# The compression of keys and values between the column blocks of the odd projections, and the bias table in the first stage

**Profiler page.** One profiled execution on the slowest core, in us unless ns is written; L12 is line 12 of the kernel. 1 busy time (PEld: TensorE's weight loads), 2 busy tenths in 40 slices (PEclk: granted clock), 3 DMA queues, 4 the chain that ended last, 5 costly groups with the idle time before them and its releaser, 6 DMA issues. The chain is left out here.

```text
span 2527.4 us, 31793 instructions
## 1 busy us (share of the span) xinstructions
PE 2244.6 (89%) x13520; PEld 1636.1 (65%) x13520; DVE 788.5 (31%) x1616; ACT 474.6 (19%) x838; POOL 202.9 (8%) x171
## 2 busy tenths in 40 slices
PE   8899978999997898899988989989988888898883
PEld 6788867888884677778874446555555555555551
DVE  7453156243310787444252231111111111111102
ACT  3222214231220444232211030000000000000001
POOL 0710000000000000650000010000000000000001
PEclk9999989999996999999999999999999999999997
DMA  9443112332315000435153447999999999999996
GB/s 283 173 133 100 51 44 101 108 126 73 120 50 155 15 22 14 168 124 171 54 120 140 167 158 314 425 426 427 425 426 426 425 426 426 426 426 426 427 427 250
DMA packets 141650, 581.43 MB, mean 230 GB/s; under 512 B 27682, under 2 KB 50326, under 8 KB 107670
## 3 DMA queue, kind: packets, MB, share of 16 engines
q1 hardware_dynamic: 127219, 428.32, 45.1%
q0 software_dynamic: 13136, 146.84, 14.1%
q10 hardware_dynamic: 1152, 4.19, 0.4%
HBM read 541.50 MB, written 37.63 MB: 229 GB/s over the span
## 5 line engine op out<-in xcount | busy, mean ns | idle before, releaser
L470 PE MATMUL ps<-w_parts,u_parts 128*128 128x512 f32 (+3 forms) x2016 | 425.7, 372 | 13.5 <-DVE u_parts L645 6.8
L2722 PE MATMUL ps<-mem,mem_u 128*64 128x256 f32 x2880 | 345.6, 394 | 76.3 <-DMA mem<-in_expert_w_up 70.4
L470 PEld LDWEIGHTS ps<-w_parts,u_parts 128*128 128x128 f32 x2016 | 362.9, 189 | 71.7 <-DVE u_parts L645 8.0
L2722 PEld LDWEIGHTS ps<-mem,mem_u 128*64 128x64 f32 x2880 | 225.3, 141 | 200.6 <-issue 108.4
L437 DVE TENSOR_TENSOR w_parts<-w_raw,w_parts 128x2048 fp32r<-128x2048 f32 (+3 forms) x76 | 171.7, 2260 | 392.9 <-ACT w_parts L432 392.9
L2807 DVE TENSOR_TENSOR mem_c<-mem_c,ps 128x256 f32<-128x256 f32 x64 | 26.9, 421 | 744.4 <-issue 652.4
L432 ACT CAST w_parts<-w_raw 128x2048 fp32r<-128x2048 f32 (+3 forms) x76 | 135.0, 1776 | 468.6 <-PE ps L470 194.3
L468 PE MATMUL ps<-u_parts,w_parts 128*128 128x512 f32 x768 | 175.3, 389 | 0.0
L1419 PE MATMUL ps<-w_parts,u_parts 128*128 128x512 f32 x768 | 175.2, 390 | 0.0
L2722 PE MATMUL ps<-mem_u 128*64 128x256 f32 x1216 | 147.4, 398 | 30.7 <-DMA mem_u<-in_expert_w_up 27.7
L2735 PE MATMUL ps<-mem,mem_c 128*64 128x512 f32 x736 | 166.2, 593 | 4.2 <-DMA mem<-in_expert_w_down 3.7
(11 more groups left out here) (374 smaller groups left out, 2225.8 us busy)
## 6 DMA issues: line engine op xcount, KB each, us to landing
mem<-in_expert_w_down SPq DMA_DIRECT2D x46, 2048.0 KB, 35.5
mem<-in_expert_w_up SPq DMA_DIRECT2D x45, 2048.0 KB, 36.3
mem<-in_expert_w_gate POOLq DMA_DIRECT2D x43, 2048.0 KB, 14.0
mem_u<-in_expert_w_up SPq DMA_DIRECT2D x19, 2048.0 KB, 36.2
mem_u<-in_expert_w_down SPq DMA_DIRECT2D x18, 2048.0 KB, 35.4
mem_u<-in_expert_w_gate POOLq DMA_DIRECT2D x18, 2048.0 KB, 13.8
w_raw<-in_od_w_in SPq DMA_DIRECT2D x18, 1024.0 KB, 5.0
ypad<-mem_u SPq DMA_DIRECT2D x128, 128.0 KB, 34.1
```

The lines of the kernel that those rows point to most:

```text
L470: mm = pe.matmul(out, u[:, x, ku, g.t * P:(g.t + 1) * P], w[y][:, kk, :], start=first, stop=last)
L2722: mm = pe.matmul(ps[SLOTS * h:SLOTS * (h + 1), bank, 0:256], x[:, kk, :], w[:, kk, 256 * h:256 * (h + 1)], start=kk == 0, stop=kk == KD - 1)
```

**Old kernel.**

| what | value |
|---|---|
| time, median of three runs | 2525.85 us (2521.52 to 2526.89) |
| span of the profiled execution | 2527.4 us |
| granted clock of TensorE, mean | 0.964 |
| TensorE (PE) busy | 2244.6 us, 89% of the span |
| VectorE (DVE) busy | 788.5 us, 31% |
| ScalarE (ACT) busy | 474.6 us, 19% |
| GpSimd (POOL) busy | 202.9 us, 8% |
| DMA | 581.43 MB, mean 230 GB/s over the span |

**Task.**

```python
def odd_layer(h, mem_n, g, w_in, cmp_pe, cmp_w1, cmp_b1, cmp_w2, w_mem_kv, w_out, rel_bias):
    u = rmsnorm(h, g)
    q, kc, vc, ks, vs, kw, vw, gl, xq, gate = split_cols(u @ w_in, ODD_SPLITS)
    c = nsa_attention(q, kc, vc, ks, vs, kw, vw, gl, cmp_pe, cmp_w1, cmp_b1, cmp_w2, rel_bias)
    m = mem_attention(xq, mem_n, w_mem_kv)
    y = jnp.concatenate([c, m], axis=-1) * jax.nn.silu(gate.astype(jnp.float32))
    return h + (y @ w_out).astype(h.dtype)

# in nsa_attention
    kcmp = compress(kv_heads(kc), cmp_pe[0], cmp_w1[0], cmp_b1[0], cmp_w2[0]).transpose(0, 2, 1, 3)
    vcmp = compress(kv_heads(vc), cmp_pe[1], cmp_w1[1], cmp_b1[1], cmp_w2[1]).transpose(0, 2, 1, 3)
    ...
        sc = jnp.einsum('bghqd,bgjd->bghqj', qb, kcmp) + head_bias(rel_c)
    ...
        oc = jnp.einsum('bghqj,bgjd->bghqd', pc, vcmp)
```

**Modification.** The stage `compress` is gone from the list. Its work is put into `odd_in`: the block "kcvc", which makes the raw keys and values, moves to second place; GpSimd's queue loads the first weight in four rounds of 2 MB into a part of `y` that is not yet used; and TensorE runs one round, as a guest, ahead of the second half of each of the blocks 2 to 5, in a bank of the other four. VectorE adds up the rounds in SBUF. The blocks 6 and 7 have the turn with SiLU and the second product as guests.

The bias table is made in `mem_in`, by four matmuls between the turn of the memory's norm and the projections of its keys. To leave four banks for it, that turn is packed into banks 0 to 3. The ring's slots are renumbered for the weights behind, and the scaling of one gate by `from31` goes to `nsa`.

```diff
-ODD_IN = column_blocks(("gate", 3620, 512, 512, False), ("q", 0, 1536, 512, True), ("kcvc", 1536, 512, 512, True), ("ks", 2048, 256, 256, True),
+ODD_IN = column_blocks(("gate", 3620, 512, 512, False), ("kcvc", 1536, 512, 512, True), ("q", 0, 1536, 512, True), ("ks", 2048, 256, 256, True),
...
+# mem_in, SyncE, ahead of the first weights
+            sp.dma_start(table[0:NBUCKET, :], d["rel_bias"]).then_inc(bias_in, 16)
+            sp.dma_start(hot[0:NBUCKET + 1, :], d["hot"]).then_inc(bias_in, 16)
...
+# mem_in, TensorE, behind the norm's turn
+            pe.wait_ge(bias_in, 32)
+            pe.wait_ge(masked, 1)
+            for c in range(4):
+                mm = pe.matmul(k.ps[0:NH, 4 + c, :], table[0:NBUCKET + 1, :], hot[0:NBUCKET + 1, 512 * c:512 * c + 512],
+                               start=True, stop=True)
+                if c % 2:
+                    mm.then_inc(t_done, 1)
             pe.wait_ge(norm_m.ready, KD)
...
+# odd_in
+        @block.gpsimd
+        def _(pool):
...
+            pool.wait_ge(tail.turned, 2 * NT)
+            for r in range(ROUNDS):
+                if r:
+                    pool.wait_ge(sum_mm, r)
+                for kv in range(2):
+                    src = d["od_cmp_w1"][0, kv].rearrange("(r t l d) n -> r d t l n", r=ROUNDS, t=NT, d=DH)[r]
+                    for t in range(NT):
+                        pool.dma_start(w1[:, kv, t, :, :], src[:, t, :, :]).then_inc(w1_in, 16)
...
+            def guest(block, bank):
+                r = block - FIRST
+                if 0 <= r < ROUNDS:
+                    pe.wait_ge(w1_in, 16 * 2 * NT * (r + 1))
+                    for i in range(PER):
+                        half, at = divmod(PER * r + i, 16)
+                        o = 16 * half + at
+                        for kv in range(2):
+                            x = k.kc2[:, kv, half, :, :].rearrange("p g s -> p (g s)")[:, o:o + 16 * (WIDE - 1) + 1:16]
+                            mm = pe.matmul(k.ps[tokens[kv], bank, 0:CMP_HID], x, w1[:, kv, i // 2, i % 2, :],
+                                           start=i == 0, stop=i == PER - 1)
+                    mm.then_inc(sum_mm, 1)
...
-            pr.tensor(pe, None, left, arrive)
+                elif FIRST <= block < TURN:
+                    pe.wait_ge(sum_out, block - FIRST + 1)
...
+            pr.tensor(pe, guest, left, arrive)
...
+# odd_in, VectorE
+                if g.t == 0 and g.part and FIRST <= g.block < TURN:
+                    r, bank = g.block - FIRST, 4 * ((g.block + 1) % 2)
+                    dve.wait_ge(sum_mm, r + 1)
+                    for kv in range(2):
+                        s = k.ps[tokens[kv], bank, 0:CMP_HID]
+                        if r:
+                            dve.wait_ge(sum_out, r)
+                            ins = dve.tensor_tensor(raw[tokens[kv]], raw[tokens[kv]], s, ALU.add)
+                        else:
+                            ins = dve.tensor_copy(raw[tokens[kv]], s)
+                    ins.then_inc(sum_out, 1)
...
-STAGES = [mem_in, even_in, even_mix, even_out, odd_in, compress, nsa, odd_out, mix_in, ssm, mix_mid, mix_out, moe]
+STAGES = [mem_in, even_in, even_mix, even_out, odd_in, nsa, odd_out, mix_in, ssm, mix_mid, mix_out, moe]
```

More of the change, by code:

```diff
@@ L231, in slot @@
     def slot(self, n):
-        return RING + (n % NRING) * SLOT
+        return RING + ((n + (n >= 4)) % NRING) * SLOT
 def weight_chunks(k):
@@ L247, in weight_chunks @@
             cols("mem_in", layer, 512 * c, 512)
-    for part in range(4):
-        w.append(("compress", d["od_cmp_w1"][0].rearrange("v (l four d) n -> d four (v l) n", d=DH, four=4)[:, part]))
     w.append(("mix_mid", d["w_fourier_out_2"][0].rearrange("(k p) n -> p k n", p=P)))
@@ L256, in weight_chunks @@
     return w
-PHASES = ["mem_in", "even_in", "even_mix", "even_out", "odd_in", "compress", "nsa", "odd_out", "mix_in", "ssm",
-          "mix_mid", "mix_out"]
+PHASES = ["mem_in", "even_in", "even_mix", "even_out", "odd_in", "nsa", "odd_out", "mix_in", "ssm", "mix_mid",
+          "mix_out"]
 SPLIT_PHASES = ("even_in", "even_out", "odd_in", "odd_out", "mix_in")
@@ L524, in tensor_turn, with turned_to @@
             for m in range(self.T):
-                t = pe.transpose(self.k.ps[:, kk, m * P:(m + 1) * P], self.dst[:, m, kk * P:(kk + 1) * P],
+                t = pe.transpose(self.turned_to(kk)[:, m * P:(m + 1) * P], self.dst[:, m, kk * P:(kk + 1) * P],
                                  self.k.ident)
             t.then_inc(self.turned, 1)
+    def turned_to(self, kk):
+        if self.T == MT:
+            return self.k.ps[:, kk // 2, 256 * (kk % 2):256 * (kk % 2) + 256]
+        return self.k.ps[:, kk, :]
     def scalar_high(self, act):
@@ L545, in scalar_out @@
         for kk in range(KD):
-            act.wait_ge(self.turned, kk + 1)
-            act.activation(self.uT[:, kk, :], self.k.ps[:, kk, 0:self.T * P], ACT.Copy,
+            act.wait_ge(self.turned, (kk | 1) + 1)
+            act.activation(self.uT[:, kk, :], self.turned_to(kk), ACT.Copy,
                            scale=self.gT[:, kk:kk + 1]).then_inc(self.ready, 1)
@@ L758, in mem_in @@
     pp = Prep(k)
+    table, hot, tab = view(k, Y0 + 2048, NH), view(k, Y0 + 2064, 2048), view(k, Y0 + 4112, 2048)
+    bias_in, masked, t_done, t_out = (k.sem("bias_" + n) for n in ("loaded", "mask_row", "biased", "negated"))
+    k.bias_stored = k.lasting_sem("bias_stored")
     zeroed, ypad_zeroed = k.sem("zeroed"), k.sem("ypad_zeroed")
@@ L792, in _ @@
             load_weights(k, sp, "mem_in")
+            sp.wait_ge(t_out, 2)
+            sp.dma_start(k.bias_dram, tab[0:NH, :]).then_inc(k.bias_stored, 16)
             sp.wait_ge(zeroed, 1)
@@ L805, in _ @@
             sp.wait_ge(pp.stored, 48)
+            sp.wait_ge(k.bias_stored, 16)
         @block.gpsimd
@@ L820, in _ @@
             norm_m.tensor_turn(pe)
+            pe.wait_ge(bias_in, 32)
[5 more added lines that the diff above has]
+                    mm.then_inc(t_done, 1)
             pe.wait_ge(norm_m.ready, KD)
             def between(i):
+                if i == 4:
+                    pe.wait_ge(t_out, 2)
                 if i == 6:
@@ L844, in _ @@
             norm_m.scalar_out(act)
+            for c in range(2):
+                act.wait_ge(t_done, c + 1)
+                act.activation(tab[0:NH, 1024 * c:1024 * c + 1024].rearrange("p (c n) -> p c n", c=2),
+                               k.ps[0:NH, 4 + 2 * c:6 + 2 * c, :], ACT.Copy, scale=-1.0).then_inc(t_out, 1)
             act.wait_ge(norm_m.squared, MT)
@@ L880, in take_read_out @@
                     ins.then_inc(pp.c_out, 1)
+            dve.memset(table[NBUCKET:NBUCKET + 1, :], -BIG).then_inc(masked, 1)
             mine = [g for g in kv.groups if g.evac == "dve"]
@@ L1477, in odd_in @@
     small, posed, posed_out = k.sem("odd_small"), k.sem("odd_positions"), k.sem("odd_positions_copied")
+    raw, w2 = view(k, k.misc, CMP_HID), view(k, k.misc + 256, 2, 2, DH)
+    b1, hid = view(k, k.misc + 768, 2, 2), view(k, k.misc + 772, 2, 2, NKV * NCMP)
+    k.kcmpT = view(k, Z0 + 10240, NKV, NCMP)
+    k.vcmp = view(k, Z0 + 10302, NKV, DH)
+    w1 = y[:, :, 512:1536].rearrange("p t (v l n) -> p v t l n", v=2, l=2)
+    cmp_small, w1_in, sum_mm, sum_out, hid_T, hid_out, k_done, k_out = (
+        k.sem("cmp_" + n) for n in ("small", "weights_loaded", "summed", "sum_added", "hidden_turned", "silu", "second",
+                                    "copied"))
+    WIDE = NKV * (NCMP + 1) - 1
+    ROUNDS, FIRST = 4, 2
+    PER = 32 // ROUNDS
+    TURN, LAST = FIRST + ROUNDS, FIRST + ROUNDS + 1
+    tokens = [slice(64 * kv, 64 * kv + WIDE) for kv in range(2)]
     with k.block() as block:
@@ L1484, in _ @@
             pr.sync(sp)
+        @block.gpsimd
+        def _(pool):
+            for kv in range(2):
+                pool.dma_start(w2[:, kv, :, :], d["od_cmp_w2"][0, kv].rearrange("(h p) n -> p h n", p=P)
+                               ).then_inc(cmp_small, 16)
+                with nc.allow_non_contiguous_dma(reason="512 biases, one per partition"):
+                    for ht in range(2):
+                        pool.dma_start(b1[:, kv, ht:ht + 1], d["od_cmp_b1"][0, kv, ht * P:(ht + 1) * P]
+                                       .rearrange("(p a) -> p a", a=1)).then_inc(cmp_small, 16)
+            pool.wait_ge(tail.turned, 2 * NT)
[6 more added lines that the diff above has]
+                        pool.dma_start(w1[:, kv, t, :, :], src[:, t, :, :]).then_inc(w1_in, 16)
+            pool.wait_ge(w1_in, 16 * 2 * NT * ROUNDS)
@@ L1486, in _ @@
         @block.tensor
         def _(pe):
+            def guest(block, bank):
[10 more added lines that the diff above has]
+                    mm.then_inc(sum_mm, 1)
+                elif block == TURN:
+                    pe.wait_ge(sum_out, ROUNDS)
+                    for ht in range(2):
+                        for kv in range(2):
```

(62 more changed lines are left out.)

**After the run.** Run time went down by 1.0%.

The changed kernel takes 2498.2 us (median, 2497.2 to 2502.7), the kernel before in the same comparison 2526.2 us. The ratio is 0.9897 with a 95% interval of 0.9883 to 0.9912: 28 us less.

What follows compares the result with a forecast made beforehand. The prediction took TensorE to bound the odd projections and the first stage, in a chain of stages. Saving 28 us on compression and 4 on attention's clock, less 3 in the first stage, gave 29 us: 2497 us, range 2487 to 2509.

Steps and rivals of the forecast that it cites:

- The separate stage owns about 46.5 us of the path, and it goes: Between the projections' last evacuation and attention's first matmul: the compression stage takes about 46.5 us, which the change removes.
- About 18 us of TensorE's own work come back: Between projection blocks: 128 matmuls, about 15 us, plus some 3 us for turns, second product and hand-overs, return to the path.
- The weight arrives in time, also behind the short "ks" block: In the odd projections: 8 MB of weight in four 2 MB rounds, each asked for one block ahead, gets about 75 us.
- The attention starts at full clock, worth 4 us: At attention's start: 24-matmul groups took 5.30 us at first and 2.86 us later; starting at full clock saves about 4 us.
- The bias table costs the first stage 3 us, part of it hidden in a wait: First stage, TensorE-bound: eight bias instructions take about 3.5 us, partly hidden in 2.2 us of waiting; 3 us added.
- 28 + 4 - 3 = 29 us: Whole kernel: 28 us from the compression stage, 4 from attention's clock, minus 3 in the first stage, reaching the end.
- The clock term: At attention's start: the saving of about 4 us expected from its first matmul groups running at full clock.
- the first stage's 3 us: In the first stage: the 3 us added for the eight bias instructions of 512 columns.
- The strongest way to lose: the loads last longer than a block: Odd projections: weight lands slower than a block lasts, TensorE waits over 10 us in each of four rounds; about 2535 us.

**Why the prediction was right, and which of its terms were not.**

The main cause of the 28 us is that the loads of the compression's first weight, 8 MB, now lie behind the matmuls of the odd projections. In the kernel before, TensorE had no projection work between 759.7 and 806.8 us, 47.1 us; in the changed kernel this gap is 1.0 us, and 17.7 us of compression work stand between the blocks. That is 28.4 us. The kernel before with the bias table alone moved tells what is in it. Its gap was 38.8 us, so 8.3 us belong to the table, and the changed kernel's first stage pays 3.3 us of them. The other 20.1 us belong to the compression: in that run TensorE waited 15.4 us for the four pieces of the weight, and its 128 matmuls took 4.2 us longer than at full clock (19.1 us in place of 15.0), which leaves about half a us for what the stage's barrier and small steps cost beyond what came back. So the stage was long because of its loads and the clock behind them, not because of its barrier. That the loads must be hidden is shown, not only argued: with all stages and all work of the changed kernel, but the four rounds (32 matmuls each, on 2 MB of weight) run in one place, the kernel took 2535.4 us against 2498.2 us, with a wait of 9.9 to 10.2 us before each round but the first. What the change brings hangs on the blocks between two rounds.

- *The separate stage owns about 46.5 us of the path, and it goes.* Right: 46.1 us went.
- *About 18 us of TensorE's own work come back.* Right: 17.7 us. The four rounds took 3.7 us each, as the full-clock piece of the kernel before had told. With these matmuls issued twice the kernel took 2514.2 us, 15 us more by the ratios, so TensorE does set the pace there.
- *The weight arrives in time, also behind the short "ks" block.* Right. The load of a round takes about 10 us from the end of the round before (the bare wait in the kernel with the rounds in one place). In the changed kernel the loads of the second and third round had 22 us, and the last, over the short block, 16.5 us (629.1 to 645.7 us); the DMA engines were idle again by 638.8 us, 7 us before that round began.
- *The attention starts at full clock, worth 4 us.* Half wrong. Its first 24-matmul group took 3.23 us in place of 5.30, but the second took 5.17 us in both kernels. The attention's third group came 16.3 us after its stage's start before and 14.4 us after it now: 1.9 us. The step that failed was to read the low clock there as left over from the idle compression stage, so that an attention that starts at full clock would keep it. The granted clock, 1.00 up to the end of the projections, falls to 0.50 within the attention's own first matmuls, with TensorE busy from the stage's first matmul on. The first row is the kernel before, the others are the changed kernel (stretch, us, busy time of PE, PEld, DVE, ACT, POOL, PEclk, DMA share, GB/s):

```profile
806.80:811.90 5.10, 5.10 (x25) 5.10 (x25) 0.10 (x1) 1.23 (x1) 1.32 (x1) 0.50 0.26 54
```

```profile
700.00:779.00 79.00, 79.00 (x350) 65.40 (x350) 16.43 (x10) 19.09 (x18) 0.00 (x0) 1.00 0.18 61
780.50:783.60 3.10, 3.07 (x25) 3.10 (x25) 1.46 (x2) 1.27 (x1) 1.37 (x1) 0.87 0.26 58
...
784.60:789.50 4.90, 4.90 (x25) 4.90 (x24) 0.42 (x1) 0.56 (x2) 0.00 (x0) 0.50 0.19 45
```

- *The bias table costs the first stage 3 us, part of it hidden in a wait.* The size fitted the profiled execution (3.3 us), the reason did not. The key matmuls that took 16.27 us in place of 14.07 in the kernel before had not lost the difference to a wait that other work could fill: behind the table they still took 15.77 us, and there the granted clock reads 0.54 from 18 to 21 us and 0.89 from 21 to 24 us with TensorE busy throughout. By these shares 0.46 and 0.11 of 3 us each were lost, 1.7 us, and that is the whole difference of 15.77 and 14.07:

```profile
18.00:21.00 3.00, 3.00 (x9) 2.41 (x9) 0.06 (x1) 2.85 (x6) 0.00 (x0) 0.54 1.05 409
21.00:24.00 3.00, 3.00 (x14) 2.60 (x13) 2.49 (x16) 2.74 (x5) 0.00 (x0) 0.89 1.03 389
```

The cost is not fixed either. In the profiled execution of the kernel before with the table alone moved, the table's matmuls took 7.00 us in place of 3.96 and the first stage grew by 6.5 us. That kernel came out at 1.0001 (0.9992 to 1.0011) of the kernel before: moving the table is worth nothing that can be measured by itself.

- *28 + 4 - 3 = 29 us.* Measured 28.0 us. The clock term was 2 us too large, and the trace's own sum, 28.4 + 1.9 - 3.3, is 27.0 us up to the attention's third group; the group came 28.2 us earlier, since the stages between the first and the odd projections were 1.2 us shorter in this execution. In the three other profiled executions with the same first stage they were 0.2 to 3.0 us longer than in the kernel before, so this is scatter without a known cause. That the forecast came within 1 us is thus partly luck: the clock term was 2 us too large, the scatter gave 1.2 us of it back, and the first stage's 3 us held in this execution while the same stage cost 4.0 and 6.5 us in others.
- *The strongest way to lose: the loads last longer than a block.* It did not happen in the change as made, but the mechanism is real. Where no blocks lie between the rounds, the kernel is 11 us slower than with the stage of its own.

**What to carry to other kernels.**

A stage that waits for its weight can be cut into rounds and put as guests between the blocks of a stage that TensorE bounds, if the time between two rounds is longer than one load: here about 10 us of load against 16 to 22 us of blocks. What is saved is the waits and the slow clock behind them (here 15.4 and 4.2 us), and TensorE's own work stays on the path in full, so subtract it. Work taken out of a stage that waits for loads gains less than it took there, since the loads behind it come into view: the bias table had 5.8 us of waiting and 7.0 us of matmuls, the stage became 8.3 us shorter without it, and the stage that took it up became 6.5 us longer in that run's profile.

**What the runs showed that was not expected.**

In the three kernels whose attention follows the projections directly, the granted clock is 0.87 to 1.00 over the attention's first 3 us and then 0.50 to 0.53, with TensorE busy all the time. In the two whose compression has a stage of its own it reads 0.50 and 0.53 from the attention's start. The work before the fall is projection matmuls at 1.00 and 1 us of idle time at the stage's start, the work at the fall is matmuls of 31 columns each with its own weight load; a group of 24 takes 5.17 us at the low clock and 2.8 to 2.9 us at full clock. What in this work makes the clock fall was not tested.

At the start of the kernel the clock differs between executions that run the same first stage. The eight matmuls of 512 columns for the bias table took 3.96 and 3.97 us in two profiled executions and 7.00 us in the two others, and the stage ended 3.3 to 6.5 us later than before. The granted clock in the records does not tell it: where the eight took 7.00 us there, it reads 1.00, but in the compression stage of the kernel before they took the same 7.00 us at a granted 0.50. There the durations are to be trusted.
